# The values of an mLSTM layer projected inside the stages of the heads, and its queries and keys from weight panels of half the contraction

## The edit

Values: of the 16 groups only the two of head 0 stay ahead of the heads. The two of head h + 1 are projected at the end of head h's stage, behind its second z group, and their panel stands there in the order of loads. Queries and keys: groups go in fours. A four has two panels of 512 rows x 512 columns (also 1 MB), one for each half of the contraction. At the first group of a four, TensorE makes chunks 0 to 3 of all four groups (into all four PSUM banks), then chunks 4 to 7 of the first; at the others only chunks 4 to 7. The first panel's buffer is free after its last product, the second's only at the end of the four. A DRAM row piece of such a panel is 2 KB, before it was 1 KB. The number of products, casts, evictions and bytes stays the same.

```diff
+        def split_panels(W, c0, groups):
+            for x in range(0, len(groups), 4):
+                own = groups[x:x + 4]
+                at = c0 + x * P
+                halves_ = []
+                for part in range(2):
+                    src = W[part * 4 * P:(part + 1) * 4 * P, at:at + 4 * P].rearrange("(c p) n -> p c n", p=P)
+                    p = add_panel(4, 4 * P, lambda raw, s=src: [(raw, s)], [])
+                    p.part, p.end = part, own[-1].key
+                    halves_.append(p)
+                for y, g in enumerate(own):
+                    g.cols, g.parts, g.four = slice(y * P, y * P + P), halves_, own
+                    g.panel, g.opens = halves_[min(y, 1)], y < 2
...
-            column_panels(W, 0, lay.lin_groups)
-            column_panels(W, 2048, lay.v_groups)
+            split_panels(W, 0, lay.lin_groups)
+            column_panels(W, 2048, lay.v_groups[0:2])
             for h in range(8):
                 column_panels(W, 4112 + 256 * h, lay.og_groups[2 * h:2 * h + 2])
                 column_panels(W, 6160 + 256 * h, lay.z_groups[2 * h:2 * h + 2])
+                if h < 7:
+                    column_panels(W, 2304 + 256 * h, lay.v_groups[2 * h + 2:2 * h + 4])
...
+        def used_up(p, first):
+            if p.part == 0 or first and p.part is None:
+                return half_used, p.at
+            return projected, p.end
...
+                if g.parts:
+                    if g is g.four[0]:
+                        for x in g.four:
+                            bank = proj.take(pe, x.key)
+                            for c in range(4):
+                                product(x, bank, c)
+                    for c in range(4, 8):
+                        product(g, proj.of(g.key), c)
+                    return
...
-                    pe.wait_ge(copied_act, B.v_groups[-1].key)
+                    pe.wait_ge(copied_act, B.v_groups[2 * h + 1].key)
...
-                for g in B.gates + B.lin_groups + B.v_groups:
+                for g in B.gates + B.lin_groups + B.v_groups[0:2]:
                     turn(g)
                 turn.drain()
...
                     turn(B.z_groups[2 * h + 1])
+                    for g in B.v_groups[2 * h + 2:2 * h + 4]:
+                        turn(g)
```

More of the change, by code:

```diff
@@ L167, in __init__ @@
         self.rows, self.chunks, self.x0, self.on, self.gain = rows, chunks, x0, on, gain
+        self.parts, self.four = None, None
         self.panel, self.opens, self.by_chunks, self.split_ahead = None, False, False, False
@@ L173, in __init__ @@
         self.at, self.chunks, self.cols, self.moves = at, chunks, cols, moves
-        self.end = None
+        self.end, self.part = None, None
 LAGS = (5, 4, 3, 2, 1)
@@ L937, in project @@
             def project(g):
-                bank = None if g.by_chunks else proj.take(pe, g.key)
+                bank = None if g.by_chunks or g.parts else proj.take(pe, g.key)
                 if g.kind == "start":
@@ L959, in product @@
             def product(g, bank, c):
-                w_hi, w_lo = hi(g.panel), lo(g.panel)
+                p, at, opens = g.panel, c, g.opens
+                if g.parts:
+                    p, at, opens = g.parts[c // 4], c % 4, g is g.four[0]
+                w_hi, w_lo = hi(p), lo(p)
                 width = g.cols.stop - g.cols.start
@@ L965, in product @@
                 x_hi, x_lo = halves_of(g.src)
-                middle = g.chunks // 2
-                if g.opens and c in (0, middle):
-                    pe.wait_ge(lo_cut, g.panel.at, c // middle)
+                middle = p.chunks // 2
+                if opens and at in (0, middle):
+                    pe.wait_ge(lo_cut, p.at, at // middle)
                 pe.wait_ge(normed_lo, g.src, c)
                 for x, (w, u) in enumerate(((w_hi, x_hi), (w_hi, x_lo), (w_lo, x_hi))):
-                    w, u = w[:, c, g.cols], u[c][:, tokens]
+                    w, u = w[:, at, g.cols], u[c][:, tokens]
                     last = c == g.chunks - 1 and x == 2
@@ L975, in product @@
                         i.then_inc(*projected.mark(g.key))
-                    elif g.key == g.panel.end and c == middle - 1 and x == 2:
-                        i.then_inc(*half_used.mark(g.panel.at))
+                    elif g.key == p.end and at == (3 if p.part == 0 else middle - 1) and x == 2 and p.part != 1:
+                        i.then_inc(*half_used.mark(p.at))
             def norm_sum(g):
@@ L1367, in cut_hi @@
                     c = halves(p)[x]
[L1368 to L1371, removed]
+                    if p.before is not None:
+                        act.wait_ge(*used_up(p.before, x == 0 and c.stop * p.cols <= p.before.chunks // 2 * p.before.cols))
                     do.copy(hi(p)[:, c, :], raw(p)[:, c, :]).then_inc(*hi_cut.mark(t, x))
```

## The program it belongs to

```python
u = rmsnorm(h, norm_gain[i])
q, k, v, ig, fg, og, z = _split(u @ w_in, B_SIZES)     # 1024, 1024, 2048, 8, 8, 2048, 2048 columns
qk = jax.nn.silu(causal_conv(jnp.concatenate([q, k], axis=-1), conv_w, conv_b))   # 4 taps
...
h = mlstm_chunkwise(qh, kh, vh, log_i, log_f)          # 8 heads: 128 per key, 256 per value
h = jax.nn.sigmoid(og) * h
h = rmsnorm(h, h_gain.reshape(8, 256))
return (h * jax.nn.silu(z)) @ w_out
```

## Where the time went without the edit

| what | value |
|---|---|
| time, median of 3 runs | 1644.05 us (1643.26 to 1646.13) |
| time of the profiled execution | 1647.36 us |
| its span in the profile | 1644.6 us |
| busy: TensorE / VectorE / ScalarE / GpSimd | 94% / 71% / 53% / 17% |
| mean granted clock of TensorE | 0.97 |
| loads of the layer's input weights, 1 MB each | 32, median 8.9 us from issue to landing |
| the same for the second layers' input weights | 56, median 5.4 us |

### Profiler output for the unedited kernel

How to read it: one execution, slowest core, us unless ns; L and a number is a source line. 1 busy time by engine, 2 the same in 40 slices (tenths; PEclk the granted TensorE clock), 3 DMA queues, 4 the chain that set the end, 5 groups by cost and what they waited for, 6 DMA issues and landing times.

```text
span 1644.6 us, 29726 instructions
## 1 busy us (share of the span) xinstructions
PE 1546.5 (94%) x12064; PEld 1436.9 (87%) x12064; DVE 1163.9 (71%) x2067; ACT 869.7 (53%) x1737; POOL 275.8 (17%) x267
## 2 busy tenths in 40 slices
PE   7988889999999988999899999999899999999986
PEld 6978889888899988789689989899899989999986
DVE  5796784676767786466956588776866589876864
ACT  4665564455647433456653246666354335676453
POOL 2122130122212113011211111112011111112011
PEclk9999989999999999999998899999899999999988
DMA  8423557444355431063257355343548454433541
GB/s 201 129 78 70 130 154 147 108 108 119 104 180 154 137 95 52 26 148 113 73 131 172 93 136 159 117 129 129 171 146 174 117 139 144 141 118 126 188 130 50
DMA packets 258225, 207.09 MB, mean 126 GB/s; under 512 B 76862, under 2 KB 250769, under 8 KB 257962
## 3 DMA queue, kind: packets, MB, share of 16 engines
q1 hardware_dynamic: 249322, 200.80, 43.7%
q10 hardware_dynamic: 8768, 4.40, 1.7%
HBM read 204.14 MB, written 1.05 MB: 125 GB/s over the span
## 4 chain that ended last, share of the span: by engine, by line
PE 62%; DVE 22%; ACT 7%; issue 3%; DMA 3%; ACTq 1%; POOL 0%; SPq 0%; POOLq 0%; DVEq 0%
PE psum L935 59%; DVE weights_lo L1804 9%; ACT weights_hi L1372 3%; DMA weights<-in_b_w_in 2%; PE psum L1081 2%; DVE neg_max L2140 1%; ACT normed_hi L1473 1%; DVE normed_lo L1961 1%; DVE residual L1941 1%; DVE arena L1974 1%; ACT squares L1471 1%; DVE arena L1979 1%; DVE squares L2136 1%; DMA weights<-in_w_in 1%; DVE arena L1858 1%
## 5 line engine op out<-in xcount | busy, mean ns | idle before, releaser
L935 PE MATMUL psum<-normed_hi,weights_hi 128*128 128x272 f32 (+1 forms) x2000 | 600.2, 300 | 20.3 <-DVE normed_lo L1961 8.5
L935 PE MATMUL psum<-normed_hi,weights_lo 128*128 128x272 f32 (+1 forms) x2000 | 576.0, 288 | 0.0
L935 PE MATMUL psum<-normed_lo,weights_hi 128*128 128x272 f32 (+1 forms) x2000 | 575.7, 288 | 0.0
L1804 DVE TENSOR_TENSOR weights_lo<-weights,weights_hi 128x1024 fp32r<-128x1024 f32 (+1 forms) x374 | 460.7, 1272 | 83.2 <-ACT weights_hi L1372 82.2
L1372 ACT CAST weights_hi<-weights 128x1024 fp32r<-128x1024 f32 (+1 forms) x374 | 373.0, 1037 | 141.0 <-PE psum L935 74.1
L935 PEld LDWEIGHTS psum<-normed_hi,weights_hi 128*128 128x128 f32 x2000 | 383.9, 192 | 38.1 <-issue 22.5
L935 PEld LDWEIGHTS psum<-normed_lo,weights_hi 128*128 128x128 f32 x2000 | 384.0, 192 | 1.8
L935 PEld LDWEIGHTS psum<-normed_hi,weights_lo 128*128 128x128 f32 x2000 | 384.1, 192 | 0.0
L935 PE MATMUL psum<-arena_rounded,weights_hi 128*128 128x256 f32 (+1 forms) x1536 | 294.7, 293 | 17.1 <-DVE arena_rounded L2119 5.3
L935 PEld LDWEIGHTS psum<-arena_rounded,weights_hi 128*128 128x128 f32 x1536 | 245.4, 194 | 23.9 <-DVE arena_rounded L2119 7.9
L935 PE MATMUL psum<-arena 128*64 128x128 f32 (+15 forms) x2104 | 249.2, 309 | 12.0 <-DVE arena L2377 10.9
(11 more groups left out here) (271 smaller groups left out, 1812.2 us busy)
## 6 DMA issues: line engine op xcount, KB each, us to landing
weights<-in_w_in SPq DMA_DIRECT2D x56, 1024.0 KB, 5.4
weights<-in_b_w_in SPq DMA_DIRECT2D x32, 1024.0 KB, 8.9
weights<-in_c_w_in SPq DMA_DIRECT2D x16, 1024.0 KB, 5.6
weights<-in_a_w_in SPq DMA_DIRECT2D x12, 1024.0 KB, 5.1
weights<-in_w_up SPq DMA_DIRECT2D x12, 1024.0 KB, 5.2
weights<-in_w_in SPq DMA_DIRECT2D x34, 256.0 KB, 4.5
weights<-in_a_w_in SPq DMA_DIRECT2D x32, 256.0 KB, 4.6
weights<-in_a_w_out SPq DMA_DIRECT2D x8, 1024.0 KB, 5.5
```

Of the source, the lines that this page charges most:

```text
L935: return do.matmul(out, lhsT, rhs, start=start, stop=stop, skip_group_check=True)
L1804: do.tensor_tensor(lo(p)[:, c, :], raw(p)[:, c, :], hi(p)[:, c, :].bitcast(F32), ALU.subtract) \
```

## Measured

The kernel now needs 2.0% more time.

| kernel | time, us | ratio to before, 95% interval |
|---|---|---|
| before | 1643.65 (1642.54 to 1646.13) | |
| after | 1676.23 (1673.4 to 1678.93) | 1.0197 (1.0179 to 1.0214) |

The account below looks back on a forecast made before the run. The prediction took TensorE to bound the value and heads' stages and VectorE the queries and keys; 1644 us, minus 6 for the fours, plus 7 for the drain ahead of head 0, gave 1645 us, range 1637 to 1651.

Parts of the forecast that it names:

- The 14 value groups cost the same where they go: Heads' stage: moved value groups add no time, as TensorE is busy 40.00 of 40 us and VectorE only 28.89.
- The queries and keys: Queries and keys stage: fours win back half of 6.9 us late-weight waits and 2.5 us clock, about 6 us.
- The clock of 0.75 that the prediction counted: Queries and keys stage: clock lost behind late-weight waits, 0.75 in a 10 us window, 2.5 us.
- VectorE's work, put at 13.5 us per four groups: Queries and keys stage: evictions, taps and low parts take VectorE 13.5 us, against 11.6 us of TensorE matmuls; unchanged by fours.
- The drain ahead of head 0: Before head 0's maps: TensorE idles 6 us until the last key is convolved, plus about 1 us of clock.
- The strongest way to the other side: 2 KB pieces land sooner, all late waits vanish, drain idles only 3 us: 1639 us; faster by over 0.2% had chance 0.31.

## Afterwards

### Why the prediction was wrong

**The main cause.** The prediction was 1645 us with a range of 1637 to 1651 us; the kernel took 1676.23 us, 2% longer than the 1643.65 us before. The cause is VectorE's order of work in the heads' stages. In each head VectorE waits some 5.3 us for the root of the head's norm (37.4 us in seven heads), and in the changed kernel the low parts of the next panel and the eviction of the first value group stand behind this wait. TensorE transposes that group one turn after projecting it, and so it stands still about 3 us in each of seven heads. Moving only the instruction that waits for the root, the scaling of the head, one turn later on VectorE brought the changed kernel from 1676 to 1640.66 us, and TensorE's wait for evictions from 26.4 to 4.6 us. The same edit in the kernel without the change took off about 0.24% (some 4 us), so nearly all of the 35 us is of the change and not of the edit.

**"The 14 value groups cost the same where they go": this is the step that failed.** It was read from busy shares: TensorE without a gap both in the stage of the values and in the heads, VectorE busy 28.89 of 40 us, hence room. Room on an engine is not order on it. VectorE's free time in the old heads was mostly one wait per head for ScalarE, 28.7 of 39.9 us in six heads (290 to 424 us), and what stood behind such a wait in its queue was not done ahead of it. That the Trainium skill says as well: the section "Engine vs sequencer instructions" of its page "PSUM — Partial Sum Buffer" has the queues of ScalarE, VectorE and GpSimd as strictly first in, first out, and the trace agrees: in the first head TensorE finished the value group at about 263.4 us, and VectorE, idle from 261.3 us, touched nothing until the scaling at 266.62 us and evicted the group at 269.72 us. The value groups brought with them a user that the old order of the heads did not have, transposes that need the eviction one turn later. They also took the place where TensorE used to make the next head's sums over its decay maps (from 316.58 us to about 320.9 us in the old trace), behind which the next panel's low parts used to be ready in time. With the values moved alone, and queries and keys as before, the kernel took 1677.77 us, so the whole loss is in this step.

**What the loss is made of.** The first load of the layer's output weights came at 454.2 us in the changed kernel and at 419.4 us with the scaling moved, 34.8 us apart. TensorE's waits for evictions account for 26.4 - 4.6 = 21.8 us of it. The rest is, by estimate, the granted clock: it is 0.83 in a window of 10 us around such a gap, so part of that window ran at the lower level, 1.2 GHz, which loses (1 - 0.83) x 10 = 1.7 us, about 12 us in seven heads. Together this makes some 34 us. One window over all seven heads says the same: from 260 to 460 us TensorE is busy 178.90 of 200 us at a mean clock of 0.94 (21.1 us idle, 0.06 x 200 = 12 us of clock), and with the scaling moved 200.00 us at 1.00. The section "HAM oscillation — how this bites in real kernels" of the page "TensorE: Matmul & The Clock Gate" of the Trainium skill tells of the same pattern in another kernel: a wait in every round of a loop, and each time a slow start behind it. The trace agrees: each of the seven gaps, 2.97 to 3.31 us long, has matmuls at the lower level behind it, though here the wait is for an eviction and not for a DMA.

**A gap cured in one place opened in the next.** With the transposes alone put one turn later, the wait for evictions left the heads, but the kernel still took 1657.49 us: TensorE's wait for low parts of weights rose from 4.3 to 17.5 us, since the subtraction that makes them stands behind the same root. Putting the root's user later freed both.

**The queries and keys: right in side, too large in size, and one term read off the wrong wait.** The prediction took 6 us off for the queries and keys in fours: half of the 6.9 us of waits for late weights, and 2.5 us of clock behind them. The fours alone, with the values in one stage, gave 1638.72 us, 0.18% under the kernel before (0.03% to 0.34%), about 3 us. The waits for late weights fell by 2.6 us (from 8.4 to 5.8 us between 150 and 460 us). The longest of them, 3.5 us, went, and with it the low clock behind it (0.83 from 208 to 218 us, an estimated 1.7 us). Together these 4.3 us are nearly the 4.4 us by which the first load of the output weights comes earlier. The clock of 0.75 that the prediction counted stands behind something else: a wait of 4.94 us for the eviction of the first value group. The fours alone have this wait too, again 4.94 us, and the low clock with it (0.83 from 228 to 238 us), so those 2.5 us were not theirs to win. That VectorE's work, put at 13.5 us per four groups, is the bound there fits with its being busy 36.02 of 40 us from 180 to 220 us in the changed kernel; no run made it lighter.

**The drain ahead of head 0: the size near, for another wait than was charged.** The prediction charged 7 us for TensorE standing until the last key is convolved, since head 0's decay maps need it. No wait stood at these maps. TensorE stood 3.57 and 1.70 us at the transposes of head 0's two value groups, whose evictions stood in VectorE's queue behind the subtraction for a panel's low parts and the last taps of the convolution, and the clock in the window behind was 0.76. That the sum is near 6 us is luck. And it was hardly a loss, for the kernel before had the like at its first value group: 4.94 us for its eviction, which stood behind such a subtraction that itself waited 3.07 us for its high part, and a clock of 0.75. With the scaling moved, the changed kernel is 1640.66 us against 1638.72 us with the fours alone. The later scaling may be worth up to some 4 us by itself (0.24% in the kernel before), so the move of the values without the root costs some 2 to 6 us by estimate (the intervals of the two runs overlap), and no run shows that it gains anything. The strongest way to the other side that the prediction named, faster through the 2 KB pieces, played no part in the outcome: the loads' median went from 8.6 to 8.0 us.

### What to carry to other kernels

Before moving work into a stage that "has room", write down for each in-order engine what will stand behind its longest wait there, and which other engine soon needs it; the waits of an engine that is off the critical path are the list to look at, not its busy share. A group whose next step on TensorE hangs on another engine's eviction is no filler: give it more turns of distance, or put the waiting instruction behind the eviction. If a cure brings back only part of a loss, look whether the next wait has the same releaser behind it.

### What the runs showed of the hardware

- Short gaps of TensorE cost clock. In the changed kernel's heads all seven (six of 2.97 us and one of 3.31 us, between stretches without a gap) were followed by the lower level: three transposes took 0.87 us instead of 0.49 us, and the 128x272 matmuls started 0.22 us apart instead of 0.126 us, for about 2.5 us. In the run with later transposes a gap of 4.30 us was followed by it and six of 1.48 us were not: the first matmuls behind them took 0.29 us, as at full clock. It does not always start right behind the gap: behind the 3.57 us ahead of head 0 the transposes still took 0.52 us, and in the kernel before the matmuls behind a gap of 3.51 us kept full speed for some 0.6 us and then ran at the lower level for 3.4 us.
- The load of a function table took 1.28 us each time, twice per head; the first of the two stands in the chain to the root, the second behind it. ScalarE had waited 2.54 us for the head's sum just before the first; loading the table ahead of that wait was not tried. The section "What ACT_TABLE_LOAD costs" of the Trainium skill's page "ScalarE: Activation LUTs" gives about 1283 ns for the load, as here. Its further 1380 ns of drain for every switch do not show in these traces: the logarithm (L1427) starts 1.30 us after the load did.
- Row pieces of 2 KB instead of 1 KB made little difference to the 1 MB loads: from 170 to 222 us the median from issue to landing was 8.0 us (5.9 to 11.3, seven loads) after and 8.6 us (8.0 to 12.4, six loads) before, against 5.4 us for loads of the same size from the second layers' weights. Why this matrix lands slower was not tried.
